# A two-layer decoder step on one core: the opening rebuilt, small loads on GpSimd's queue, the constants prepared between the projection's halves

### What does this kernel compute?

```python
h = rms_norm(x, p['norm_mix'][0])              # x * rsqrt(mean(x*x) + eps) * gain
z = gelu(h @ w_uv)                             # 1024 -> 6144
u, v = split(z, 2)
v = rms_norm(v, sgu_gain)
x = x + (u * (causal(w_sgu) @ v + b_sgu)) @ w_o    # per group of 128x128
x = x + hierarchical_moe(rms_norm(x, norm_ffn))    # routers, 16 experts, top 2
lam = exp(sum(lam_q[0]*lam_k[0])) - exp(sum(lam_q[1]*lam_k[1])) + lam_init   # layer 1's attention
```

### What was edited?

The loads of K and of the mixing norm's gains go to SP's queue, behind x and ahead of the weights, and SP no longer waits for the small loads. The other fourteen small loads go to GpSimd's queue, behind two computations that GpSimd is given. The first norm goes tile by tile: each has its own variance, sqrt, reciprocal and scaled copy, on ScalarE for tiles 0, 2 and 4 and on GpSimd for 1 and 3. A sqrt of a cleared element stands ahead of the first square. high() of the first block goes ahead of norm_high(), low() ahead of norm_low(). product() runs all chunks of the first half of the columns, then all of the second; the first one starts when three tiles' low parts are there, and waits for five before its second half. The transposes of w_sgu and the preparation of the constants stand between the parts of the projection, the Exp on ScalarE behind the second part, ahead of the gate's sqrt, and the rest of lambda behind the experts of layer 0.

```diff
@@ sync
+            sp.dma_start(K[:, :], a["geometry"]).then_inc(ld_c, 16)
+            sp.dma_start(gains[:, 0:2, :], a["norm_mix"].rearrange("l (p c) -> p l c", c=DC)).then_inc(ld_c, 16)
             w_uv = a["w_uv"][0].rearrange("(p c) n -> p c n", c=DC)
             for k in range(RING):
-                if k == 1:
-                    sp.wait_ge(ld_w, 16 * N_SMALL)
                 load(UV0 + k, w_uv[:, :, k * 256:(k + 1) * 256], (DC, 256))
@@ gpsimd
+            for k, t in enumerate((1, 3)):
+                g.wait_ge(first_vector, first_rs(t))
+                g.tensor_scalar(xn[:, t], x[:, t, :].rearrange("p (f c) -> p c f", c=DC), rstd[:, t:t + 1], 1.0,
+                                ALU.mult, ALU.mult).then_inc(first_xg, 1)
...
+            for dst, src in mats:
+                g.dma_start(dst, src, allow_slow_non_contiguous=True).then_inc(ld_w, 16)
             g.memset(zeros[:, :], 0.0).then_inc(zero_set, 1)
@@ scalar
-            s.dma_start(K[:, :], a["geometry"]).then_inc(ld_c, 16)
...
-            for dst, src in mats:
-                s.dma_start(dst, src, allow_slow_non_contiguous=True).then_inc(ld_w, 16)
...
+            def first_square(t):
+                r = rows_of(t)
+                s.wait_ge(ld_x[t], 16)
+                s.activation(xn[0:r, t].rearrange("p c f -> p (c f)"), x[0:r, t, :], ACT.Square,
+                             accum_out=ss[0:r, t:t + 1]).then_inc(first_scalar, 1)
+            def first_sqrt(t):
+                s.wait_ge(first_vector, first_var(t))
+                s.activation(root[:, t:t + 1], ss[:, t:t + 1], ACT.Sqrt).then_inc(first_scalar, 1)
+            def first_norm(t):
+                r = rows_of(t)
+                s.wait_ge(first_vector, first_rs(t))
+                s.activation(xn[0:r, t], x[0:r, t, :].rearrange("p (f c) -> p c f", c=DC), ACT.Copy,
+                             scale=rstd[0:r, t:t + 1]).then_inc(first_scalar, 1)
             s.wait_ge(prep_init, 1)
-            norm_a(0, lambda e, t: e.wait_ge(ld_x[t], 16))
-            s.wait_ge(norm_xn, 5)
-            s.wait_ge(norm_sq_v, 2)
+            s.activation(root[:, 39:40], vss[:, 0, 0:1], ACT.Sqrt)
+            first_square(0)
+            first_sqrt(0)
+            first_norm(0)
+            first_sqrt(1)
+            first_square(2)
+            first_sqrt(2)
+            first_norm(2)
+            first_sqrt(3)
+            first_square(4)
+            first_sqrt(4)
+            first_norm(4)
+            high(UVC, UV0, 0)
+            s.wait_ge(first_scalar, first_of("xn4"))
+            s.wait_ge(first_xg, 2)
             norm_high(0, 0, hh)
-            high(UVC, UV0, 0)
-            s.wait_ge(prep_lam, 1)
-            s.activation(lam_s[:, 2:4], lam_s[:, 0:2], ACT.Exp).then_inc(prep_lame, 1)
...
+            s.wait_ge(prep_lam, 1)
+            s.activation(lam_s[:, 2:4], lam_s[:, 0:2], ACT.Exp).then_inc(prep_lame, 1)
             s.wait_ge(gate_var, 1)
@@ tensor
-                for c in range(DC):
-                    for half in range(2):
+                for half in range(2):
+                    if half:
+                        between()
+                    for c in range(DC):
...
-            pe.wait_ge(ld_c, 16)
+            pe.wait_ge(ld_c, 32)
             norm_t(0, 0)
-            pe.wait_ge(norm_lo, 5)
+            pe.wait_ge(norm_lo, 3)
             pe.sem_inc(mm, 1)
             for part in range(2):
                 if part == 1:
-                    pe.wait_ge(prep_v, 1)
+                    pe.wait_ge(ld_w, 16 * N_SMALL)
+                    for g in range(NG):
+                        ins = pe.transpose(ps[:, 5 + g // 4, (g % 4) * P:(g % 4 + 1) * P], w_st[:, g, :], ident)
+                    ins = pe.transpose(ps[:, 7, 0:GC], sg_st, ident[0:GC, 0:GC])
+                    ins.then_inc(prep_tp, 1)
...
+                        if c < 2:
+                            pe.wait_ge(prep_v, 1)
@@ vector
+            def first_variance(t):
+                if t in (1, 3):
+                    e.wait_ge(ld_x[t], 16)
+                    link(e, e.tensor_tensor_reduce(xn[:, t].rearrange("p c f -> p (c f)"), x[:, t, :], x[:, t, :],
+                                                   1.0, 0.0, ALU.mult, ALU.add, ss[:, t:t + 1]))
+                else:
+                    e.wait_ge(first_scalar, first_of(f"sq{t}"))
+                e.tensor_scalar(ss[:, t:t + 1], ss[:, t:t + 1], 1.0 / D, EPS, ALU.mult, ALU.add)\
+                    .then_inc(first_vector, 1)
+                e.wait_ge(first_scalar, first_of(f"root{t}"))
+                e.reciprocal(rstd[:, t:t + 1], root[:, t:t + 1]).then_inc(first_vector, 1)
+            for t in range(5):
+                first_variance(t)
+            e.wait_ge(ld_c, 32)
+            norm_turned(0, [0], [hT])
+            low(UVC, UV0, 0)
             norm_low(0, hh)
-            low(UVC, UV0, 0)
...
             for part in range(2):
                 if part == 1:
+                    prepare()
                     e.wait_ge(zeroed, 16 * -(-ROWS // P))
...
             moe_v(0)
+            lam_parts()
             norm_v(2, lambda q, t: q.wait_ge(moe_comb, t + 1), [None], [hT])
```

More of the change, by code:

```diff
@@ L370, in build, with first_of, first_var, first_rs @@
         ld_c, ld_w, ld_pt, ld_bs = sem("ld_c"), sem("ld_w"), sem("ld_pt"), sem("ld_bs")
+        first_scalar, first_vector, first_xg = sems("first", "scalar vector xg")
+        FIRST = ["sq0", "root0", "xn0", "root1", "sq2", "root2", "xn2", "root3", "sq4", "root4", "xn4"]
+        def first_of(what):
+            return FIRST.index(what) + 1
+        def first_var(t):
+            return 2 * t + 1
+        def first_rs(t):
+            return 2 * t + 2
         (prep_init, prep_tp, prep_v, prep_lam, prep_lame) = sems(
@@ L988, in _, with product @@
         def _(pe):
-            def product(chunk, pair, w, rhs_h, rhs_l, i=0, first=True, last=True):
+            def product(chunk, pair, w, rhs_h, rhs_l, i=0, first=True, last=True, between=lambda: None):
                 pe.wait_ge(split_lo, i * 12 + (chunk + 1))
-                for c in range(DC):
-                    for half in range(2):
+                for half in range(2):
+                    if half:
+                        between()
+                    for c in range(DC):
                         to = ps[:, 2 * pair + half, 0:HALF]
@@ L1067, in _ @@
                         pe.wait_ge(uv_gelu, i * 12 + (max(c - 1, 0) + 1 if part == 0 else 24 + c))
[L1068 removed]
+                        product(24 * part + c, c % 2, low_parts(UV0 + 12 * part + c // 2, c % 2), of(hh), of(hT_parts), i,
+                                between=lambda: pe.wait_ge(norm_lo, 5))
                         if part == 1 and c >= 1:
@@ L1339, in norm_v, with norm_turned @@
                     e.wait_ge(rows_out, 16)
-                if n == 0:
-                    e.wait_ge(ld_w, 16 * N_SMALL)
+                norm_turned(n, gain, into)
+            def norm_turned(n, gain, into):
                 before = 9 * n
@@ new lines, in _, with prepare @@
+            for t in range(5):
[3 more added lines that the diff above has]
+            low(UVC, UV0, 0)
+            norm_low(0, hh)
+            def prepare():
+                e.wait_ge(ld_c, 32)
+                e.wait_ge(ld_w, 16 * N_SMALL)
+                e.wait_ge(prep_tp, 1)
+                for half in range(2):
+                    e.tensor_tensor(wT[:, 4 * half:4 * half + 4, :],
+                                    ps[:, 5 + half, :].rearrange("p (g t) -> p g t", g=4),
+                                    c_["causal"].unsqueeze(1).broadcast_to([P, 4, P]), ALU.mult)
+                e.tensor_copy(sgain[:, :], ps[:, 7, 0:GC])
+                for layer in range(2):
+                    e.tensor_copy(wr[:, layer, :, 0:NEG], wrg_st[:, layer, :].rearrange("p (c g) -> p c g", c=DC))
+                    for q in range(NEG):
+                        e.tensor_copy(wr[:, layer, :, NEG + 4 * q:NEG + 4 * q + 4],
+                                      wre_st[:, layer, q, :].rearrange("p (c k) -> p c k", c=DC))
+                link(e, e.tensor_tensor(lam_st[:, 0, :], lam_st[:, 0, :], lam_st[:, 1, :], ALU.mult))
+                e.tensor_reduce(lam_s[:, 0:2], lam_st[:, 0, :].rearrange("p (m d) -> p m d", m=2), AX_X, ALU.add)\
+                    .then_inc(prep_lam, 1)
+                e.tensor_scalar(subg[:, :], subg[:, :], 1.0 - LAM_INIT, None, ALU.mult).then_inc(prep_v, 1)
@@ L1408, in _, with lam_parts @@
+            def lam_parts():
+                e.wait_ge(prep_lame, 1)
+                link(e, e.tensor_tensor(lam_s[:, 4:5], lam_s[:, 3:4], lam_s[:, 2:3], ALU.subtract))
+                link(e, e.tensor_scalar(neglam[:, :], lam_s[:, 4:5], -LAM_INIT, None, ALU.add))
             e.sem_inc(uv_ev, 1)
```

80 lines of the change are left out of this document (29 added, 51 removed).

### What does the profiler show before the change?

The page is one execution under the profiler, slowest core; times in us unless marked ns, Lnnn a source line. Parts: engine busy times, 40 slices in busy tenths (PEclk is TensorE's granted clock), DMA queues, the critical chain, the costliest instruction groups (busy, mean ns, idle before and its releaser), DMA issues. The chain is left out here.

```text
span 1573.3 us, 22571 instructions
## 1 busy us (share of the span) xinstructions
PE 1257.1 (80%) x8931; PEld 1097.9 (70%) x8931; DVE 605.7 (38%) x1165; ACT 438.7 (28%) x1018; POOL 161.9 (10%) x129
## 2 busy tenths in 40 slices
PE   2799999987999837888842998947997963888890
PEld 1799999986999737777732998835335963777770
DVE  2322133349322331111116369879665332111115
ACT  4323244442212400000006443327444240000001
POOL 0300000004000020000011035551000002000002
PEclk9899999999999758999985999968998955999995
DMA  8562322221222126888881256561452204788855
GB/s 242 213 256 87 100 81 81 83 91 56 82 81 81 54 109 224 321 319 323 320 269 68 81 173 217 203 247 54 161 183 85 81 0 179 297 322 321 323 218 200
DMA packets 113408, 270.88 MB, mean 172 GB/s; under 512 B 11094, under 2 KB 69742, under 8 KB 105134
## 3 DMA queue, kind: packets, MB, share of 16 engines
q1 hardware_dynamic: 92768, 230.77, 41.3%
q0 software_dynamic: 9424, 33.13, 5.6%
q10 hardware_dynamic: 11142, 5.96, 1.4%
HBM read 225.43 MB, written 44.40 MB: 172 GB/s over the span
## 5 line engine op out<-in xcount | busy, mean ns | idle before, releaser
L999 PE MATMUL ps<-hT_parts,wh 128*128 128x260 f32 x1280 | 367.6, 287 | 0.0
L1145 PE MATMUL ps<-U,ring 128*128 128x128 f32 x2048 | 240.9, 279 | 44.4 <-DVE U L1604 44.4
L1145 PEld LDWEIGHTS ps<-U,ring 128*128 128x128 f32 x2048 | 235.1, 195 | 52.1 <-issue 33.5
L999 PEld LDWEIGHTS ps<-hT_parts,wh 128*128 128x128 f32 x1280 | 247.1, 193 | 0.0
L997 PE MATMUL ps<-x_parts,wh 128*128 128x260 f32 x768 | 220.1, 287 | 8.7 <-ACTq L764 7.9
L998 PE MATMUL ps<-x_parts,ring_parts 128*128 128x260 f32 x768 | 217.8, 284 | 0.0
L1366 DVE TENSOR_TENSOR ring_parts<-ring,wh 128x1024 fp32r<-128x1024 f32 x80 | 97.9, 1224 | 249.4 <-ACT wh L725 249.4
L997 PE MATMUL ps<-V_parts,wh 128*128 128x260 f32 x512 | 148.4, 290 | 7.3 <-DVE U_parts L1482 4.3
L997 PEld LDWEIGHTS ps<-x_parts,wh 128*128 128x128 f32 x768 | 145.9, 190 | 9.1 <-ACTq L764 8.0
L998 PE MATMUL ps<-V_parts,ring_parts 128*128 128x260 f32 x512 | 147.0, 287 | 0.0
L998 PEld LDWEIGHTS ps<-x_parts,ring_parts 128*128 128x128 f32 x768 | 145.7, 190 | 0.0
(11 more groups left out here) (249 smaller groups left out, 1761.1 us busy)
## 6 DMA issues: line engine op xcount, KB each, us to landing
ring<-in_w_e_gate SPq DMA_DIRECT2D x32, 1024.0 KB, 4.9
ring<-in_w_e_up SPq DMA_DIRECT2D x32, 1024.0 KB, 7.7
ring<-in_w_e_down SPq DMA_DIRECT2D x32, 1024.0 KB, 8.6
ring<-in_w_uv SPq DMA_DIRECT2D x24, 1024.0 KB, 5.5
U<-slots_dram SPq DMA_DIRECT2D x32, 512.0 KB, 5.6
slots_dram<-U SPq DMA_DIRECT2D x32, 512.0 KB, 9.0
ring<-in_cache_k SPq DMA_DIRECT2D x32, 512.0 KB, 4.4
ring<-in_cache_v SPq DMA_DIRECT2D x32, 512.0 KB, 5.1
```

Source lines behind the costliest of these rows:

```text
L999: ins = pe.matmul(to, wh[:, chunk % 2, c, :], rhs_l(c, half), start=False, stop=last and c == DC - 1)
L1145: ins = pe.matmul(ps[:, 2 + q, f * SLOTS:(f + 1) * SLOTS], w[:, c, (f % 2) * P:(f % 2 + 1) * P], xsT[:, q, c, :], start=c == 0, stop=c == ...
```

### What were the times without the change?

| | |
|---|---|
| median of 3 runs | 1572.93 us (1572.87 to 1575.43) |
| the profiled execution's span | 1573.3 us |
| TensorE busy | 1257.1 us, 80% |
| VectorE, ScalarE, GpSimd busy | 605.7, 438.7, 161.9 us |
| TensorE by slice, in tenths (40 slices of 39 us) | 2799999987999837888842998947997963888890 |
| matmuls of product(), by first operand (L997 and L998 each) | 768 + 512 + 384 |

### Did it help?

Change in run time: -1.6%.

The changed kernel took 1550.61 us (median of 4 runs, 1548.44 to 1553.3), the kernel before 1572.9 on the same chip (4 runs, 1572.18 to 1575.43): a ratio of 0.9844, with a 95% interval of 0.982 to 0.9868. The gain is 22.3 us; the forecast was 18.0, with a range that allowed for 10.9 to 23.9.

The account below looks back on a forecast made before the run. TensorE was taken as fed by an opening that ScalarE, issuing sixteen DMAs, held up. Terms: -20.8 (start) + 1.3 (transposes between the halves) + 1.5 (Exp at the gate) = -18.0, from 1572.9 to 1555 us, range 1549 to 1562.

Parts of the forecast that it names:

- The start: Opening: TensorE's first product starts at 26.9 instead of 47.7, 20.8 us sooner.
- x at 6.0: Opening: tile 0 of x, with K behind it, is ready for ScalarE's square at 6.0, bounds 5.0 and 6.9.
- The evacuations: Opening, VectorE: eight evacuations at 0.735 us and one of 0.23, ending at 22.2.
- ScalarE and VectorE to and fro: First norm, tile by tile: 1.16 us from square to variance, 0.7 from a square's end to its copy, no table load.
- rival (d): First norm: handovers stall or the table reloads at each square, TensorE starts near 35, total 1563; chance 0.07.
- GpSimd's copies: First norm: GpSimd's scaled copies of tiles 1 and 3 take 2.5 us each, ends 1 and 5; even 5 costs nothing by itself.
- (a): Opening: VectorE's small operations run free beside GpSimd's copies; 1555, own range 1551 to 1559; chance 0.62.
- (b): Opening: GpSimd holds VectorE's 128x1 operations like the 128x2, 2.9 us more, 1558; with 5 us copies 1563; chance 0.18.
- The clock: First product: TensorE idles from about 21.5 to 26.9, its clock falls again, and the slow start stays unchanged.
- Rival (c): Opening: the clock stays up, or x comes at 5; 2.7 to 3.7 us less, 1552; chance 0.08.
- What was moved: Transposes between the halves cost 1.3 us, Exp at the gate 1.5; VectorE's preparation, lam_parts and small loads stay hidden.
- The order of the matmuls: product(): going half by half instead of chunk by chunk costs 0 over 4,992 matmuls, spacing staying 0.12.

Follow-up runs that it names:

- small_act: Changed kernel with the fourteen small loads back on ScalarE's queue ahead of its first square; 1570.64 us (one run).
- k_act: Changed kernel with K and the mixing gains issued first on ScalarE's queue, beside x instead of behind it; 1554.91 us (one run).
- bulk: Changed kernel with one first norm for all tiles as before: one sqrt, five copies on ScalarE; 1555.82 us (one run).
- two_wide: Changed kernel with the variances of tiles 2 and 4 written as 128x2 instead of 128x1; 1555.99 us (one run).
- after_again: The changed kernel measured once more, unedited; median of 6 runs 1552.96 us, ratio 0.9876 to the kernel before.
- after_side: The changed kernel unedited, a third set, on the chip of a kernel with three further edits; median of 4 runs 1550.15 us, ratio 0.9859.
- warm: Changed kernel with 36 unread transposes of the identity on TensorE between the last transpose of x and the first product; 1551.79 us (one run).
- prep_late: Kernel before with only w_sgu's transposes and the preparation moved between the halves, Exp to the gate, lam_parts behind the experts; median of 10 runs 1573.95 us, ratio 1.0008.
- w_open: Changed kernel with w_sgu and its gain loaded behind the first weight block and turned in the opening while VectorE evacuates; 1551.17 us (one run).
- exp_moe: Changed kernel with the Exp of lambda behind the first Exp of layer 0's experts instead of ahead of the gate's sqrt; 1551.31 us (one run).
- chunk_major: Changed kernel with product() in its old chunk-by-chunk order, the first product waiting for all five low parts; 1553.02 us (one run).
- the three edits: Changed kernel with Exp behind the experts' Exp, w_sgu turned in the opening, and 36 unread transposes; medians 1550.95 (4 runs) and 1548.34 us (5 runs).

### Why was the prediction right and where it was too small?

**What bounds the kernel: right.** (It counted sixteen DMAs on ScalarE; they were seventeen.) ScalarE's queue of DMAs was the delay, and everything behind the first product moved with it. small_act shows it by itself: 19.7 of the 23.5 us at the start.

**The start: the step that failed.** It was forecast at 26.9 and came at 24.17, 2.7 sooner. Term by term:

| us | forecast | measured | difference |
|---|---|---|---|
| square of tile 0 starts | 6.0 | 4.44 | -1.6 |
| from there to the first evacuation | 10.1 | 9.68 | -0.4 |
| nine evacuations | 6.1 | 4.93 | -1.2 |
| low() of the first weights | 1.2 | 1.13 | -0.1 |
| norm_low's start to the first product | 3.5 | 3.99 | +0.5 |

The evacuations are the difference from 14.12 to 19.05, the next two those to 20.18 and 24.17.

- *x at 6.0.* The prediction counted back from tile 1, used at 8.26, at 1.39 us a tile, to 6.9 for tile 0 beside K. It then said that with K behind x it would come "sooner, at most by 2 us", took 0.9 of that, and gave 5.0 as the lower bound. These are the times from issue to landing of x's four large DMAs before, in k_act and in the changed kernel (us, min/median/max; the first tile's is the least and the last one's the most):

```profile
DMA to landing us min/median/max: 5.8/7.3/8.9
DMA to landing us min/median/max: 5.2/6.8/8.6
DMA to landing us min/median/max: 3.7/4.9/6.3
```

The first was issued at 0.8 in each, so tile 0 landed at 6.6 before, 0.3 sooner than it was read, and at 4.4 after, 2.1 sooner, where 0.9 was taken. K and the gains alone are 1.57 of that by k_act. The pace of the tiles was not the error: bulk, with K behind x, used tiles 1 and 3 at 5.60 and 8.63, 1.5 a tile, about as far apart as beside K. K's 0.7 MB pushed the whole row of tiles back, and that shift was mis-sized. K itself was no obstacle behind x: TensorE's first transpose, which waited for it and the gains, started at 10.74 (forecast 12.9), and VectorE wanted the turned tiles at 14.12.
- *The evacuations.* 0.735 us apiece came from a pair in the earlier trace rows with 3.50 us of idle ahead of it, for TensorE. The group of that line in the changed kernel (ns min/median/max, first and last start):

```profile
L1410 DVE TENSOR_TENSOR hT<-ps,gains x9: 210/679/692, 14.1 to 18.9; 128x512 f32<-128x512 f32 x8, 128x64 f32<-128x64 f32 x1
```

One takes 679 ns, as before (691), but from start to start it is 4.8 / 8 = 0.60: they overlap when all their tiles are ready. The pair of before was spaced 0.78 (1.47 less 0.69), between waits for TensorE's transposes; the row's own bracket warned of it. The last two large pieces of before stood 0.61 apart (1.29 less 0.68), about as in the changed kernel:

```profile
36.71 1.29 DVE L1359 TENSOR_TENSOR hT<-ps,gains 128x512 f32<-128x512 f32 x2
```

- *ScalarE and VectorE to and fro.* The handovers were as forecast: 1.26 from square 0 to variance against 1.16, and 0.27 and 0.23 around the reciprocal. ScalarE overlapped roots 1 and 3 with the squares behind them (8.38 and 8.47 for the first pair, 0.1 apart where the forecast had the root's 0.2), which makes about half of the 0.4. The squares behind a sqrt had no table load, so rival (d) is out.
- *norm_low.* Three tiles come to 3.4 us as forecast, but the product starts some 0.5 after them; the prediction allowed 0.1.

**GpSimd's copies: right, with a price 0.4 too high.** They took 2.11 and 2.12 us (forecast 2.5). (The estimate worked out from the rate in the Trainium skill, GPSIMD Engine Reference, section 7, was 2.5 too, above what was measured.) VectorE's reduction of tile 3, two inputs wide, was held: 1.91 instead of 1.21 us, and ended at 12.05. It cost nothing, but with less to spare than the forecast's limit of 14.1 says, since all came sooner: tile 3's variance was ready at 12.25, and ScalarE, just done with tile 2's copy, took its root at 12.36. The 128x1 variances took 0.15 beside the copy, so (a) held and not (b), and two_wide shows the same place with (b) in force.

**The clock: right in kind.** It fell while TensorE idled ahead of the first product (0.50 in the window of 22 to 24), and came back between 28 and 30:

```profile
28.00:30.00 2.00, 2.00 (x15) 2.00 (x15) 0.00 (x0) 0.00 (x0) 0.00 (x0) 0.79 0.99 171
```

Product to Gelu took 9.48, in after_again 8.68 and in after_side 9.97, before 9.88: 0.4 and 1.2 less and 0.1 more than the "unchanged" of the prediction, so the 0.4 of the table is within the spread of one kernel. Rival (c)'s 2.7 for a clock that stays up is what warm reached, 2.1 to 2.5 of it.

**What was moved: right.** The transposes cost 1.2 between the halves in the changed kernel and 1.25 in prep_late (forecast 1.3), and w_open took them off again. The Exp at the gate cost 1.3 and 1.5 (forecast 1.5), and exp_moe took that off. (The Trainium skill, ScalarE: Activation LUTs, section What ACT_TABLE_LOAD costs, has 2.66 us for a switch. Here the Exp starts 1.30 and the sqrt 1.29 after its load, which is the load of 1.28 and no more, so the measurement stands against the 2.66.) VectorE's preparation between the halves started at 166.19, was over at about 170.1, and lay under the product. The 14 small loads took GpSimd from 14.90 to 24.99, 10 us at 0.54 to 0.96 each, between the 8 and the 24 that were worked out, and the stores of zeros waited for the product anyway, as told.

**The order of the matmuls: right.** By chunk_major nothing is paid for it from the first Gelu to the last of u.

**The sum.** The forecast -18.0 misses -2.7 at the start, -0.7 up to the last Gelu of u (the clock, and a stretch 0.3 shorter), and -0.3 for the two terms at the halves and the gate: -21.7, what the marks show. The mechanisms were all in place, and two terms of the start were mis-sized, both on the long side: what the first tile of x gains when K no longer runs beside it (0.9 taken; 1.57 measured by k_act for K and the gains, 2.1 against the kernel before), and the nine evacuations (6.1 taken, 4.93 measured), priced by a pair that waited for TensorE. From 1572.9 these -21.7 give 1551.2, inside the range. That the first set's ratio puts the time 0.6 below it takes the spread behind the gate as well, which no term of the prediction holds.

### What carries over to other kernels?

Before a duration is taken from a row, look at its bracket: an instruction that waited for its producer just before shows the producer's pace. When a transfer is taken out of another's way, ask how far the whole row behind it moves up, and not only how far apart its pieces stand: K's 0.7 MB, issued beside x, held back the first tile by 1.6 us and left the tiles about as far apart as they were. An engine that stands first in a kernel's chain should issue next to no DMAs ahead of its first work, however small: fourteen small ones cost 20 us here. Work moved out of an opening is a gain only if it lands where its engine is free or its table is already loaded: moved to a busy place, it was worth nothing by itself.

### What did the runs show of the hardware that was not expected?

- **Issuing from ScalarE isn't a fixed price.** The same seventeen issues kept it until 21.2 us in one kernel (before) and 19.4 in another (prep_late), and fifteen of them until 22.05 in small_act. Most took 0.3 to 1.2 us, some 1.3 to 3.6, and not always the same ones: b_sgu's took 0.60 us before and 3.57 in small_act, w_router_group's 3.15 and 0.67. What makes an issue long no run here shows. GpSimd needed 0.54 to 0.96 us for each of the fourteen.
- **Two inputs or two columns are what gets held.** Beside one scaled copy on GpSimd, VectorE's 128x1 tensor_scalar took 0.15 us, the 128x2 took 1.35 until the copy's end, and the reduction over 128x1024 took 1.91 instead of 1.21.
- **A stage can have two lengths.** In the first router's stage the granted clock rose or stayed at half, in executions of one kernel too, and that is 4 us of 1550. A profile that differs by 4 us behind the edit needs this window looked at before the edit is blamed or praised.
- **Idle transposes pay.** 36 transposes that nobody reads kept TensorE at 2.4 GHz and saved 2.1 us up to the first Gelu and 1.4 up to the gate. By the end no more than part of the 4.4 us of the three edits could be told from the spread.
